# Four edits ahead of the expert stage: prompt compression turned round, third scores moved, unused products added, page copies started later

**Profile.** One profiled execution on the slowest core, in us unless ns is written; L12 is line 12 of the kernel. 1 busy time (PEld: TensorE's weight loads), 2 busy tenths in 40 slices (PEclk: granted clock), 3 DMA queues, 4 the chain that ended last, 5 costly groups with the idle time before them and its releaser, 6 DMA issues.

```text
span 1595.7 us, 22043 instructions
## 1 busy us (share of the span) xinstructions
PE 1513.4 (95%) x8565; PEld 712.0 (45%) x8565; DVE 546.0 (34%) x1184; ACT 316.4 (20%) x711; POOL 53.5 (3%) x121
## 2 busy tenths in 40 slices
PE   8999998999989999999999999999999999999996
PEld 5547554666766675333333333333333333333332
DVE  4511333244457432623323232232322322322323
ACT  2301221234236400311111111111111111111112
POOL 5410000000000000000000000000000000000000
PEclk9999998799999999999999999999999999999998
DMA  9933356134464396699999999999999999999995
GB/s 344 390 126 106 119 185 133 54 106 182 146 172 160 92 304 284 238 374 427 428 428 427 428 428 428 428 427 427 428 428 428 428 427 428 428 428 428 426 427 225
DMA packets 99712, 507.33 MB, mean 318 GB/s; under 512 B 19126, under 2 KB 57386, under 8 KB 73896
## 3 DMA queue, kind: packets, MB, share of 16 engines
q1 hardware_dynamic: 95522, 482.78, 76.2%
q0 software_dynamic: 4080, 23.73, 4.0%
q10 hardware_dynamic: 54, 0.05, 0.0%
HBM read 499.38 MB, written 28.06 MB: 331 GB/s over the span
## 4 chain that ended last, share of the span: by engine, by line
PE 32%; DMA 30%; DVE 3%; issue 1%; SPq 0%; ACT 0%; DVEq 0%
DMA wring<-w_gu 25%; PE bank L2133 14%; PE bank L2174 8%; DMA zf<-w_gu 4%; PE bank L1983 3%; PE bank L1994 2%; PE bank L2075 1%; PE bank L1966 1%; DVE zf L2504 1%; DVE zf L2506 1%; DVE zf L2502 1%; DMA wring<-w_branch_n 1%; PE bank L2003 0%; PE bank L1962 0%; PE bank L2108 0%
## 5 line engine op out<-in xcount | busy, mean ns | idle before, releaser
L2133 PE MATMUL bank<-wring,zf 128*64 128x512 f32 x1600 | 360.4, 596 | 25.0 <-DMA wring<-w_gu 24.7
L2133 PEld LDWEIGHTS bank<-wring,zf 128*64 128x64 f32 x1600 | 108.7, 136 | 250.3 <-issue 192.4
L2486 DVE SCALAR_TENSOR_TENSOR x<-bank,wt,x 128x512 f32<-128x512 f32 x155 | 104.9, 744 | 196.3 <-PE bank L2075 196.3
L2174 PE MATMUL bank<-wring,zf 128*64 128x512 f32 x768 | 170.1, 595 | 0.7
L2217 ACT ACTIVATE zf<-bank 128x512 f32<-128x512 f32 (+1 forms) x133 | 75.8, 594 | 316.1 <-PE bank L2174 214.8
L2133 PE MATMUL bank<-zf 128*64 128x512 f32 x448 | 100.8, 596 | 6.2 <-DMA zf<-w_gu 6.2
L2492 DVE TENSOR_TENSOR zf<-bank,zf 128x512 f32<-128x512 f32 x32 | 22.1, 692 | 224.6 <-ACT zf L2217 224.6
L2174 PEld LDWEIGHTS bank<-wring,zf 128*64 128x64 f32 x768 | 53.4, 137 | 98.9 <-issue 96.9
L954 PE MATMUL bank<-uT,w_slots 128*128 128x320 f32 x256 | 81.1, 465 | 1.2 <-ACT zf L1087 1.2
L2075 PE MATMUL bank<-zf,eqw 64*128 64x512 bf16 x558 | 69.3, 380 | 0.0
L1983 PE MATMUL bank<-zf,wring 128*128 128x320 f32 x240 | 65.1, 433 | 1.6 <-DMA wring<-w_branch_n 1.3
(11 more groups left out here) (530 smaller groups left out, 1699.3 us busy)
## 6 DMA issues: line engine op xcount, KB each, us to landing
wring<-w_gu SPq DMA_DIRECT2D x100, 2048.0 KB, 32.6
wring<-w_dn SPq DMA_DIRECT2D x48, 2048.0 KB, 34.5
zf<-w_gu SPq DMA_DIRECT2D x28, 2048.0 KB, 32.8
zf<-w_dn SPq DMA_DIRECT2D x16, 2048.0 KB, 34.3
w_slots<-w_in SPq DMA_DIRECT2D x11, 2048.0 KB, 8.7
kv_linear<-cache_kv POOLq DMA_DIRECT2D x64, 256.0 KB, 5.3
kv_stage<-kv_linear SPq DMA_DIRECT2D x16, 1024.0 KB, 9.2
w_slots<-w_in SPq DMA_DIRECT2D x4, 1024.0 KB, 7.8
```

The source lines that it names most:

```text
L2133: last = pe.matmul(half(2 + gu, h), xe[:, k % 4, k // 4, :], m.ring[slot(k // 2)][:, o:o + H], start=False, stop=(k == KD - 1))
L2174: last = pe.matmul(half(4, h), atT[:, k % 4, k // 4, :], m.ring[slot(4 + k // 4)][:, o:o + H], start=(k == 0), stop=(k == 7))
L2486: dve.scalar_tensor_tensor(part(r), m.bank[SCATTER_BANKS[r]][:, :], wt[:, r // 2, bass.ds(i - 1, 1)], part(r), ALU.mult, ALU.add).then_inc ...
```

**Old kernel.**

| | before |
|---|---|
| median of 3 runs | 1600.58 us (1599.12 to 1600.83) |
| profiled execution, its span | 1597.34 us, 1595.7 us |
| TensorE busy | 1513.4 us (95%) |
| DMA, mean over the span | 318 GB/s |

**Computes.**

```python
def cmp_segments(rows, w):
    R = CMP_LEN // CMP_STRIDE                      # 2
    seg = rows[:, :nseg * CMP_STRIDE].reshape(B, nseg, CMP_STRIDE, N_KV, N_HD)
    return jnp.einsum('bnsgd,rsde->rbnge', seg, w.reshape(R, CMP_STRIDE, N_HD, N_HD))

def cmp_blocks(segs, b):
    nc = segs.shape[2] - R + 1
    return sum(segs[r, :, r:r + nc] for r in range(R)) + b

def nsa_prompt(q, kv, gates, w_cmp, b_cmp):
    ck = cmp_blocks(cmp_segments(kv[:, :, 0], w_cmp[0]), b_cmp[0])
    cv = cmp_blocks(cmp_segments(kv[:, :, 1], w_cmp[1]), b_cmp[1])
    ...
```

**Patch.**

- Page copies: GpSimd waits until the first four groups of products of the projection are done before it issues the first copy.
- The front's end: three products whose result nothing reads, ahead of the last row tile's first transpose, and five more behind the last transpose.
- Compression: keys and values (64x15) are now the stationary side and the weights (64x128) the moving side, so that blocks are rows of the result; the two groups write different quarters. ScalarE and VectorE copy the result once each; eight small products with a shifted identity add the two halves, for the keys in transposed form and for the values as rows, and the bias is added as each is read out. A bias row for the values is loaded by two more DMAs.
- `scores(2)` stands ahead of the first `compressed_T` and no longer behind it.

```diff
             pool.wait_ge(s_pages, 16)
+            pool.wait_ge(s_pd, 4)
             for b in range(NB):
...
+            def stay_busy(n):
+                for _ in range(n):
+                    pe.matmul(m.bank[5][:, 0:128], m.tri[:, :], m.ident[:, :], start=True, stop=True)
...
                 for t, n in enumerate(TILE_ROWS):
+                    if k == 0 and t == 2:
+                        stay_busy(3)
                     if k == 0:
                         pe.wait_ge(s_hn, t + 1)
...
                 last.then_inc(s_hT, 1)
+            stay_busy(5)
...
-        upp = sb("cmp_upper", [128, 2, CST])
-        cvT = sb("cvpT", [128, NC_P])
+        blk = sb("cmp_blocks", [HD + CST, 2, 128])
+        bvr = sb("cmp_bias_row", [NC_P, 128])
...
+                sp.dma_start(bvr[:, g * HD:(g + 1) * HD], a.b_cmp[0, 1:2].to_broadcast((NC_P, HD))).then_inc(s_b, 16)
...
-                        last = pe.matmul(m.bank[4 + g][:, i * CST:(i + 1) * CST], m.wc[g * HD:(g + 1) * HD, i, r, :],
-                                         m.kT[g * HD:(g + 1) * HD, i, r:r + CST * NC_P + 1:CST], start=(r == 0), stop=(r == CST - 1))
+                        last = pe.matmul(m.bank[4 + g][g * HD:g * HD + CST, i * 128:(i + 1) * 128],
+                                         m.kT[g * HD:(g + 1) * HD, i, r:r + CST * NC_P + 1:CST], m.wc[g * HD:(g + 1) * HD, i, r, :],
+                                         start=(r == 0), stop=(r == CST - 1))
             last.then_inc(s_c, 1)
             fill(6)
-            pe.wait_ge(s_ck, 1)
-            pe.transpose(m.bank[5][0:NC_P, 0:128], cvT[:, :], m.ident[:, :]).then_inc(s_ct, 1)
+            pe.wait_ge(s_ce, 2)
+            for half in range(2):
+                for g in range(2):
+                    at = half if g == 0 else 1 - half
+                    rows = slice(g * HD, g * HD + CST)
+                    pick = m.ident[rows, g * HD + half:g * HD + half + NC_P]
+                    cols = slice(at * HD, (at + 1) * HD)
+                    pe.matmul(m.bank[4][g * HD:(g + 1) * HD, 256:256 + NC_P], blk[rows, 0, cols], pick, start=(half == 0), stop=(half == 1),
+                              skip_group_check=True)
+                    last = pe.matmul(m.bank[5 + g][0:NC_P, 256:256 + HD], pick, blk[rows, 1, cols], start=(half == 0),
+                                     stop=(half == 1), skip_group_check=True)
+            last.then_inc(s_ct, 1)
             fill(7)
             pe.wait_ge(s_cv, 1)
+            pe.wait_ge(s_ck, 1)
...
                     if U == 0:
                         fill(more.pop(0))
+                    if U == 0:
+                        scores(2)
                     compressed_T(U // 4)
-                    if U + 2 < NTURN:
+                    if 0 < U < NTURN - 2:
                         scores(U + 2)
...
-            for g in range(2):
-                last = act.activation(upp[g * HD:(g + 1) * HD, :, :],
-                                      m.bank[4 + g][(1 - g) * HD:(2 - g) * HD, 0:2 * CST].rearrange("p (i n) -> p i n", i=2), ACT.Copy)
-            last.then_inc(s_ce, 1)
+            act.activation(blk[0:CST, :, :], m.bank[4][0:CST, 0:256].rearrange("p (i c) -> p i c", i=2), ACT.Copy).then_inc(s_ce, 1)
             act.wait_ge(s_ct, 1)
-            act.activation(m.cvp[:, :], m.bank[5][0:NC_P, 0:128], ACT.Copy).then_inc(s_cv, 1)
+            act.wait_ge(s_b, 64)
+            act.activation(m.ckp[:, :], m.bank[4][:, 256:256 + NC_P], ACT.Identity, bias=m.bcmp[:, 0:1]).then_inc(s_cv, 1)
...
-            dve.wait_ge(s_ce, 1)
-            dve.wait_ge(s_b, 32)
-            for i, dst in enumerate((m.ckp, cvT)):
-                for g in range(2):
-                    rows = slice(g * HD, (g + 1) * HD)
-                    last = dve.scalar_tensor_tensor(dst[rows, :], m.bank[4 + g][rows, i * CST:i * CST + NC_P], m.bcmp[rows, i:i + 1],
-                                                    upp[rows, i, 1:CST], ALU.add, ALU.add)
+            dve.wait_ge(s_c, 1)
+            dve.tensor_copy(blk[HD:HD + CST, :, :], m.bank[5][HD:HD + CST, 0:256].rearrange("p (i c) -> p i c", i=2)).then_inc(s_ce, 1)
+            dve.wait_ge(s_ct, 1)
+            dve.wait_ge(s_b, 64)
+            for g in range(2):
+                cols = slice(g * HD, (g + 1) * HD)
+                last = dve.tensor_tensor(m.cvp[:, cols], m.bank[5 + g][0:NC_P, 256:256 + HD], bvr[:, cols], ALU.add)
             last.then_inc(s_ck, 1)
```

**Outcome.** Change in run time: -0.93%.

The changed kernel takes 1583.93 us (median of 4 runs, 1581.39 to 1583.97) beside 1599.85 us for the kernel before in the same session (4 runs, 1597.62 to 1600.83). The ratio is 0.9907 with a 95% interval of 0.9892 to 0.9922, so it is faster by 15.9 us. The profiled execution took 1582.3 us from the first to the last instruction, 13.4 less than before (1595.7).

The account below looks back on a forecast made before the run. TensorE was taken to bound the kernel up to the expert stage, a weight stream whose start moves with the mixers. Gains of 4.2 + 2.5 + 3.2 + 1.8 = 11.7 us gave 1589 us, range 1583 to 1597.

Parts of the forecast that it names:

- the third scores: Ahead of the first compressed transposes: the scores fill TensorE's 1.87 us wait for compressed probabilities, gaining 1.8 us.
- the compression: Behind the front: 128 products at 0.068 us take 8.7 us, 1.0 less; kept clock makes eight filling products 2.2 us cheaper.
- the page copies: Early front: holding copies back removes the 2.38 us wait for the third weight chunk and the slow row behind, 4.2 us.
- the unused products: Front's end, clock at 0.54 from 255 to 270 us: they shorten the idle time ahead; 2.5 of some 5 us taken.
- The strongest way to a slower kernel: Compression products don't overlap, 0.13 us each, 6.9 us more; copies' wait moves to a later chunk: about 1605 us; slower 0.04.

**Why the prediction came out right, and where its steps missed.**

The forecast was 1589 us (1583 to 1597), faster by 11.7 us, as a sum of four gains of TensorE ahead of the experts. Measured were 1583.93 us, near the lower end of the range, and 15.9 us less than the kernel before; in a second session the same kernel gained 9.6 us (1584.53 beside 1594.16). The direction and the range held. Of the four terms of the sum the third scores failed in their mechanism, the compression came out by errors that cancelled, the page copies held in their mechanism with a size that varies, and the unused products came out near their size without being shown to cause it.

**The main cause.** TensorE sets the time ahead of the expert stage, and it reached the sample's attention 13.7 us sooner (401.90 us against 415.61), while the stage behind took as long as before (986.6 us against 986.3 from the first product with `w_out`). Of these 13.7 us, 4.0 come from the front, where the third weight chunk is no longer late, and 9.7 from the stretch between the front's end and the prompt's second turn, where the time at half clock fell from about 34 to 7 us and waits went away with it. In the second session's trace TensorE got there at 404.98 us, 10.6 us sooner than in the kernel before.

**What the first comparison owes to chance.** The changed kernel took nearly the same in both sessions. The kernel before took 1599.85 us in the first and 1594.2 to 1594.9 us in three later ones. Its one trace (1597.34 us), from which the forecast took its sizes, was a slow case: from the compression to the compressed scores it took 16.80 us and from there to the second turn 24.27 us, while the same code took 15.14 or 15.15 us in three other traces and 21.43 us in two. So 4.5 of the 13.7 us go back to how long the clock stayed low in that one execution.

**How the time divides.** In the first pair of traces (the kernel before and the changed kernel, first session) the page copies give the largest single part, 4.0 us. As the only edit they gave 4.8 us (1589.37 beside 1594.16), half of the 9.6 that the whole change gained in the same session. But with them alone undone the kernel still took 1585.04 us beside 1594.29, 9.2 us less, so the times fix no share for them.

**Page copies: 4.2 us forecast, 4.0 in the first pair of traces; the mechanism held, the size is not fixed.** TensorE's waits for the third weight chunk were 2.4, 4.3 and 6.7 us in the three traces with early copies, and there was none for it in the seven with late ones. The forecast took one trace's wait (2.4 us, and 1.8 for the slow products behind it) for a fixed quantity. The early loads show the reason, by issue, size and median time to landing. In the kernel before:

```profile
state_ce<-state_C SPq DMA_DIRECT2D x2, 1024.0 KB, 18.3
reused<-w_mq SPq DMA_DIRECT2D x1, 512.0 KB, 13.3
reused<-w_mk SPq DMA_DIRECT2D x1, 512.0 KB, 17.1
```

In the changed kernel:

```profile
state_ce<-state_C SPq DMA_DIRECT2D x2, 1024.0 KB, 9.5
reused<-w_mq SPq DMA_DIRECT2D x1, 512.0 KB, 6.5
reused<-w_mk SPq DMA_DIRECT2D x1, 512.0 KB, 7.8
```

Without the copies beside them they land in half the time and are through before the third chunk is asked for, and the slowest chunk lands in 17.1 us and not 23.9. By the Trainium skill, "DMA: Bandwidth & Descriptors", section on queues, rings and completion order, each DMA engine goes round the queues that have work, packet by packet, so a second queue takes its share from the first; the trace agrees that the loads share the engines with the copies, with 18.3 us beside them against 9.5 us without for the two loads of 1 MB. That the copies might then collide with a later chunk was seen too, once, as a wait of 0.85 us.

**Compression: 3.2 us forecast, 3.3 in the first pair, by terms that were wrong and cancelled.** The compression's 64 products (two records each in the trace) took 0.056 us a record (7.18/128) and not the 0.068 that I had read off the weighted values, a gain of 2.5 us and not 1.0. The filling products behind them ran at full clock as forecast (2.42 us, not 4.63). But the sum left out the eight small products that now add the halves: they take 290.54 - 288.85 = 1.7 us where a transpose of 0.2 us stood, and that took 1.5 us back. By the Trainium skill, "TensorE: Matmul & The Clock Gate", section "Wait — 56ns, not 53.3ns?", back-to-back matmuls of 128 columns start 55.6 ns apart at full clock; the trace agrees, with 56.1 ns from record to record. The forecast also took the new form for the cheaper one. By the records at full clock it is not: in the kernel before, 40 of the old ones started in 2 us, 0.050 us each (stretch, TensorE busy, granted clock):

```profile
288.00:290.00 2.00, 2.00 (x40) 1.00 0.00 0
```

What the new form gains is that the clock stays up: it fell while the old products ran in all five traces of the old form, and never in five of the new one. With the old form alone put back the part from the first compression product to the compressed scores took 15.15 us instead of 13.49, so 1.7 us is what the edit gains when the clock is not as low as in the first trace, and the 3.3 that met the forecast is luck twice over.

**Third scores: 1.8 us forecast, 3.9 in the first pair and 1.1 in a later trace.** The step that failed is that the gain is the idle time of 1.87 us that the scores fill. The compressed transposes started 9.08 to 9.10 us after the compressed scores in all ten traces, with the third scores ahead or behind. Where TensorE waits ahead of them it is for VectorE, whose softmax sets that start. What is gained is the scores' own time, which is no longer on the path behind the transposes, and what they cost there depends on the clock. In the trace of the kernel before it was low for 10 us at that place, so the transposes, and the scores and filling products behind them, were slow (24.27 us from the compressed scores to the second turn); with the scores put behind in the changed kernel it was low for 3.4 us, and the same part took 21.43 us. With the scores ahead it took 20.34 or 20.35 us in all seven traces, whatever the clock did. As the only edit this move gave 1.5 us of time, at the edge of what the runs resolve.

**Unused products at the front's end: 2.5 us forecast, 2.5 in the first pair, 1.7 in the mean.** With the eight products left out of the changed kernel the clock fell in the transposes and was low for 10.3 us, and the part from the front's last transposes to the compression took 29.47 us. In six traces with them it took 26.85 to 30.02 us, depending on whether the clock fell behind the front all the same, and in four without them 29.31 to 31.10 us. That they help is likely by these means, and not shown, as the ranges overlap and the time without them (1585.19 us) is level with the whole change.

**The strongest way to a slower kernel** that the prediction named was that the turned products would cost a full transpose each, 0.13 us, and a later chunk would be late. They cost 0.056 us, and the later chunk 0.85 us at most. The price of about 1605 us that was set on it does not follow as it stands: 6.9 us on top of 1600.6 is 1607.5, and which gain was taken off again was not said.

**What stays open.** The four gains of the traces don't add up in the times. Each kernel with one edit undone (1585.0 to 1587.0 us) is within the uncertainty of the whole change (1584.5 us), though the late copies alone gave 4.8 us. The compression and the unused products were not run as the only edit. How often the wait for the chunk and each low stretch occur in executions without a profile was not seen. The old form with unused products among its own (1600.85 us) did not hold the clock, so no run compares the old form and the new one at equal clock; only the rows above do.

**What to carry to other kernels.**

Look for the first wait of the bounding engine for a load, and ask what else the DMA engines carry while that load and the ones just ahead of it are under way: bulk copies that nobody needs for 300 us can be held until the first weights are through. Where the clock falls within a row of small products, price the work behind it too, and try the other operand as the stationary side; unused work sprinkled in can make it worse (23.5 us with it where 8.75 stood). And read a gain that depends on a DMA wait or on the clock from several traces, since one trace shows one case of it.

**What was not expected of the hardware.**

- The same code had different low stretches from run to run: between the front's last transposes and the compression, with the same instructions, the clock was low for no time (the part took 26.85 us), 3.4 us (28.44) or 6.8 us (30.02).
- One unused product for every four of the old compression left the clock at half for 24 us, longer than without them (7 us).
- The wait for the same weight chunk, with the same loads ahead of it, was 2.38, 4.25 and 6.66 us.
